# Gathers of key and value pages paced by TensorE's pieces, turned weights later in a slot, last slot's remains later in the gates

## The edit

GpSimd issues the gathers in pairs, and ahead of each pair it waits until TensorE has finished a certain piece of a unit in `PACED`. The 8 pairs of keys wait for pieces 0, 1, 2 of B1, 0, 1, 2 of B2, 0 and 1 of B3. The 8 pairs of values, still behind `s_ktr`, wait for piece 2 of B3 (long done), pieces 0, 1, 2 of the second key unit, 0, 1, 2 of the first value unit, and 0 of the second value unit. The end of a piece is told by a new semaphore `s_pace`, that of a third piece by `s_unit`. In slots 2 to 15 `turn_weights` stands behind step 10 instead of step 7, and ScalarE issues the table load for SiLU ahead of `keep_weights` instead of behind it. In the gates `turn_weights(15)` goes behind gate 2 (was 1), `attend` and `out_y(14)` behind gate 4 (was 3), `turn_x` behind 5 (was 3), `state` behind 8 (was 6), `out_y(15)` behind 11 (was 9); ScalarE evacuates gate 2 ahead of the copy of the last weights.

```diff
--- before.py
+++ after.py
@@ -84,6 +84,7 @@
 N_UNIT = U_DOWN + 4 * KT
 SPLIT = ([U_DT] + [U_B + n for n in range(GROUPS)] + [U_K, U_K + 1, U_V, U_V + 1]
          + [U_SLOT + 2 * t + 1 for t in range(XT)])
+PACED = [U_B + 1, U_B + 2, U_B + 3, U_K + 1, U_V, U_V + 1]
 RING = 5
 SETS = 2
 LAG = 2
@@ -244,7 +245,7 @@
         s_own, s_xo = sem("s_own"), sem("s_xo")
         s_xh, s_xl, s_wh, s_wl = sem("s_xh"), sem("s_xl"), sem("s_wh"), sem("s_wl")
         s_ptab, s_pidx = sem("s_ptab"), sem("s_pidx")
-        s_kpg, s_vpg = sem("s_kpg"), sem("s_vpg")
+        s_kpg, s_vpg, s_pace = sem("s_kpg"), sem("s_vpg"), sem("s_pace")
         s_cumw, s_out = sem("s_cumw"), sem("s_out")
         s_h0in, s_hdo = [sem(f"s_h0in{n}") for n in range(4)], [sem(f"s_hdo{n}") for n in range(4)]
         s_kh, s_kl, s_qh, s_ql = sem("s_kh"), sem("s_kl"), sem("s_qh"), sem("s_ql")
@@ -383,6 +384,7 @@
 
             def all_tokens(u, b0, between=()):
 
+                paced = u in PACED
                 i_split = SPLIT.index(u)
                 pe.wait_ge(s_wl, i_split + 1)
                 order = [(k, n) for n in range(3) for k in range(KT)]
@@ -392,6 +394,8 @@
                                 k == KT - 1)
                     if i == len(order) - 1:
                         op.then_inc(s_unit, 1)
+                    elif paced and k == KT - 1:
+                        op.then_inc(s_pace, 1)
                     for f in between:
                         f(i)
 
@@ -643,7 +647,7 @@
                 def between(i):
                     if i == KT - 1 and t == 0:
                         slot_zero_b0()
-                    if i == (KT - 1 if t > 1 else KT + 4) and t:
+                    if i == (KT + 2 if t > 1 else KT + 4) and t:
                         pe.wait_ge(s_zg, t + 1)
                         turn_weights(t - 1)
                     if i == KT + 5 and t == 0:
@@ -689,16 +693,17 @@
                 if n == 3:
                     pe.wait_ge(s_ab, XT)
                 out_units(O_GATE + n, [U_GATE + n], xo[:, :, 4:CW])
-                if n == 1:
+                if n == 2:
                     pe.wait_ge(s_xw, 2 * last)
                     turn_weights(last)
-                if n == 3:
+                if n == 4:
                     attend(last)
                     out_y(last - 1)
+                if n == 5:
                     turn_x(last)
-                if n == 6:
+                if n == 8:
                     state(last)
-                if n == 9:
+                if n == 11:
                     out_y(last)
             pe.wait_ge(s_pvc, XT)
             for n in range(KT):
@@ -959,8 +964,8 @@
                     store_state(t - 2)
                 load_state(t)
                 if t:
+                    act.preload_act_table_set("silu_and_others")
                     keep_weights(t - 1)
-                    act.preload_act_table_set("silu_and_others")
                     slot_silu(t - 1)
                 act.wait_ge(s_zg, t + 1)
                 fn(hT[:, t, :], hT[:, t, :], ACT.Silu).then_inc(s_zs, 1)
@@ -985,9 +990,10 @@
 
             gate(0)
             gate(1)
+            gate(2)
             keep_weights(last)
             slot_silu(last)
-            for n in range(2, 2 * KT):
+            for n in range(3, 2 * KT):
                 gate(n)
             store_state(last)
             act.wait_ge(s_rms, 1)
@@ -1369,14 +1375,24 @@
             ts(pidx[:, :], ptab[:, :], 128.0, cst[:, C_ROW:C_ROW + 1], ALU.mult, ALU.add).then_inc(s_pidx, 1)
             pool.wait_ge(s_pidx, 1)
 
-            def load_pages(cache, s):
+            def piece_done(n):
+
+                unit, piece = divmod(n, 3)
+                if piece < 2:
+                    pool.wait_ge(s_pace, 2 * unit + piece + 1)
+                else:
+                    pool.wait_ge(s_unit, PACED[unit] + 1)
+
+            def load_pages(cache, s, first):
                 for n in range(PAGES):
+                    if n % 2 == 0 and first + n // 2 >= 0:
+                        piece_done(first + n // 2)
                     pool.indirect_dma_start(out=page[:, n, :], out_offset=None, in_=cache,
                                             in_offset=bass.IndirectOffsetOnAxis(ap=pidx[:, n:n + 1], axis=0)).then_inc(s, 16)
 
             pool.wait_ge(s_xl, KT)
             pool.wait_ge(s_xo, 16)
-            load_pages(cache_k, s_kpg)
+            load_pages(cache_k, s_kpg, 0)
 
             def keep_tail(i, ct):
                 pool.wait_ge(s_raw, i + 1)
@@ -1385,7 +1401,7 @@
             pool.wait_ge(s_dt, 11)
             pool.dma_start(cum_scr, dtu[:, 0:OWN]).then_inc(s_cumw, 16)
             pool.wait_ge(s_ktr, 8)
-            load_pages(cache_v, s_vpg)
+            load_pages(cache_v, s_vpg, 8)
             for n in range(GROUPS):
                 pool.wait_ge(s_rawc, n + 1)
                 copy(tail[:, 20 + n, :], rawc[:, n, OWN:OWN + NTAIL]).then_inc(s_tail, 1)
```

## The program it belongs to

```python
proj = x @ w_in                                    # z, xBC, dt, q, k, v, gates
xbc, conv_state = causal_dwconv(xbc, conv_prev, conv_w, conv_b)
y, h_last = ssd_scan(xs_h, dt, a, bm, cm, ssm_h0)  # Mamba-2 branch, 32 heads
y = gated_rms_norm(y + xs_h * d_skip, z, ssm_norm_w)
ssm_out = y @ w_ssm_br
# stick-breaking attention: prompt over 1024 keys, decode over 2048 cached keys in 16 pages
attn_out = attend(q, k, v, sb_logit_bias) @ w_attn_br
mixed = sigmoid(g_ssm) * ssm_out + sigmoid(g_attn) * attn_out
x = layer_norm(ALPHA * x + mixed @ w_out)
x = layer_norm(ALPHA * x + square(relu(x @ w_up)) @ w_down)
```

## Where the time went without the edit

| | us |
|---|---|
| median of 3 runs | 730.58 (713.67 to 738.8) |
| the profiled execution's own time | 713.46 |
| its span, slowest core (7) | 711.6 |
| spans of cores 0 to 3 | 694.4, 690.9, 692.5, 694.2 |
| spans of cores 4 to 7 | 699.6, 709.7, 703.7, 711.6 |
| TensorE busy, core 7 | 678.0 (95%) |
| VectorE, ScalarE, GpSimd busy | 348.4, 302.9, 189.1 |

### Profiler output for the unedited kernel

One profiled execution on the slowest core, in us unless ns is written; L12 is line 12 of the kernel. 1 busy time (PEld: TensorE's weight loads), 2 busy tenths in 40 slices (PEclk: granted clock), 3 DMA queues, 4 the chain that ended last, 5 costly groups with the idle time before them and its releaser, 6 DMA issues.

```text
span 711.6 us, 12842 instructions; the slowest of 8 cores (690.9 to 711.6 us)
## 1 busy us (share of the span) xinstructions
PE 678.0 (95%) x5326; PEld 653.8 (92%) x5326; DVE 348.4 (49%) x547; ACT 302.9 (43%) x512; POOL 189.1 (27%) x309
## 2 busy tenths in 40 slices
PE   7988999699999999999999999998999999999995
PEld 7988988699989999999899999997999989999995
DVE  5347742105577778787777777786102030000003
ACT  4236413103477776767676777766110021110002
POOL 0180006203024433334333444434200102220000
PEclk9998999699999999999999999999999999999999
DMA  8741363205202222222222122228988867889810
GB/s 253 251 147 46 94 204 104 72 3 185 77 19 74 79 78 75 76 78 78 78 75 55 43 73 78 78 75 252 349 286 289 293 236 243 291 289 301 299 62 31
DMA packets 36026, 102.66 MB, mean 144 GB/s; under 512 B 4832, under 2 KB 12416, under 8 KB 35968
## 3 DMA queue, kind: packets, MB, share of 16 engines
q1 hardware_dynamic: 29248, 94.47, 40.8%
q0 software_dynamic: 2112, 5.27, 2.3%
q10 hardware_dynamic: 4608, 2.10, 1.0%
HBM read 98.83 MB, written 2.99 MB: 143 GB/s over the span
## 4 chain that ended last, share of the span: by engine, by line
PE 50%; DVE 25%; ACT 15%; issue 7%; DMA 2%; SPq 0%; ACTq 0%; DVEq 0%
PE PS L680 27%; ACT work L747 10%; DVE xs L1048 10%; PE PS L380 6%; PE PS L382 5%; DVE work L1228 5%; PE PS L381 5%; DVE work L1219 3%; ACT L967 3%; PE PS L407 2%; DVE xs L1045 2%; DMA work<-x 1%; DVE big L1243 1%; ACT xown L747 1%; DMA ring<-w 1%
## 5 line engine op out<-in xcount | busy, mean ns | idle before, releaser
L380 PE MATMUL PS<-xh,wh 128*128 128x342 f32 x600 | 199.9, 333 | 8.7 <-issue 7.1
L382 PE MATMUL PS<-xh,wl 128*128 128x342 f32 x600 | 194.1, 323 | 2.8 <-issue 2.6
L381 PE MATMUL PS<-xl,wh 128*128 128x342 f32 x600 | 194.4, 324 | 1.7 <-issue 1.7
L747 ACT ACTIVATE work<-work 128x1024 f32<-128x1024 f32 (+5 forms) x83 | 77.7, 943 | 152.0 <-DVE work L1338 109.6
L380 PEld LDWEIGHTS PS<-xh,wh 128*128 128x128 f32 x600 | 115.1, 192 | 10.5 <-issue 8.7
L381 PEld LDWEIGHTS PS<-xl,wh 128*128 128x128 f32 x600 | 115.1, 192 | 4.4 <-issue 4.4
L382 PEld LDWEIGHTS PS<-xh,wl 128*128 128x128 f32 x600 | 115.1, 192 | 3.0 <-issue 3.0
L1048 DVE SCALAR_TENSOR_TENSOR xs<-raw,convp_sb,xs 128x1028 f32<-128x1028 f32 x60 | 83.1, 1385 | 2.1
L1357 DVE SCALAR_TENSOR_TENSOR work<-work,PS 128x129 f32<-128x129 f32 x8 | 2.3, 290 | 111.1 <-PE PS L680 111.1
L407 PE MATMUL PS<-xo,ring 128*128 128x129 f32 (+1 forms) x448 | 53.6, 275 | 0.0
L407 PEld LDWEIGHTS PS<-xo,ring 128*128 128x128 f32 x448 | 51.8, 191 | 0.4 <-issue 0.4
(11 more groups left out here) (201 smaller groups left out, 1055.8 us busy)
## 6 DMA issues: line engine op xcount, KB each, us to landing
ring<-w SPq DMA_DIRECT2D x92, 512.0 KB, 5.3
late<-w SPq DMA_DIRECT2D x72, 512.0 KB, 5.4
work<-x SPq DMA_DIRECT2D x4, 513.0 KB, 8.5
big<-x SPq DMA_DIRECT2D x4, 513.0 KB, 14.0
big<-cum_scr SPq DMA_DIRECT2D x16, 128.0 KB, 4.3
kT_v<-h ACTq DMA_DIRECT2D x16, 64.0 KB, 2.2
hl<-hlast POOLq DMA_DIRECT2D x16, 64.0 KB, 2.5
hd<-kT_v ACTq DMA_DIRECT2D x16, 64.0 KB, 2.0
```

The source lines that it names most:

```text
L380: mm(out, w_hi, hi, start=start, stop=False)
L381: mm(out, w_hi, lo, start=False, stop=False)
L382: return mm(out, w_lo, hi, start=False, stop=stop)
L747: return nc.scalar.activation(out, in_, f, **kw)
```

## Timing with the edit

New time over old: 0.971, so faster.

The changed kernel takes 694.66 us in the median of 10 executions, the kernel before, beside it, 732.91 us in the median of 10. Compared over undisturbed executions the ratio is 0.971, with a 95% interval of 0.969 to 0.974. The profiled execution took 694.31 us, 2.7% less than the one profiled before (713.46).

A forecast was written before the change was run, and what follows sets the result against it. Pauses beside gathers cost core 7 21.0 us; without them core 0 is slowest at 694.4, its slots bound by VectorE's and ScalarE's loop. 694.4 - 0.5 - 3.0 = 690.9, plus 1.9 around it: 693 us; range 688 to 718, own range 690 to 698.

The forecast's parts named there:

- The pauses go: Paced gathers end TensorE's idle pauses in both gather stretches: 21.0 us gained on core 7, 17.2 us of the metric.
- The rival of pauses that stay: TensorE's pauses at the gathers stay as they are despite pacing: 710.0 us, chance 0.18.
- that of half of them: TensorE's pauses at the gathers shrink by half, as a pair still brings some: 699.5 us, chance 0.17.
- a backlog of gathers that builds up: Core 7's pauses begin 11 us after the values' series starts and end with it, so they look like a backlog.
- The rival against it, that the cause sits in the die: Argument for unchanged pauses (710.0 us, chance 0.18): die 1 has them and die 0 not, with the same gathers.
- third rival: Pauses follow the time over which gathers are spread, 63.7 us at half cost, 31.5 us: 720.5 us, chance 0.08.
- Pages in time: Last value gather issued at 136.1 us, landed at 139.1, read at 142.33: 3.2 us to spare.
- The 5 us more: Estimate for the last pair of value gathers, if descriptors wait for VectorE's port; TensorE would wait 2 us. Not expected.
- Turned weights: In the slots, moved three steps later: gain 0 to 0.6 us, taken 0.5; 0.4 us a pair then waited at `turn_x`.
- Last slot: In the gates, later places for the last slot's remains remove waits of 1.24 and 1.76 us: 3.0 us taken.
- The sum: Whole kernel: 694.4 - 0.5 - 3.0 = 690.9 us of span, with 1.9 us around it 693 us.

The follow-up runs named there:

- Experiment 1: The changed kernel without its gates on GpSimd, 16 gathers back to back again; profiled execution 710.75 us, median of four 713.94 us.
- experiment 4: The changed kernel with the gathers of keys back to back and only those of values paced; median 702.63 us.
- experiment 8: The changed kernel without its gates and with all gather indices pointing at page 0; profiled execution 717.82 us.
- experiment 10: The changed kernel with turned weights back at step 7 and the table load behind the copy; median 694.63 us beside 695.3 of the changed kernel.
- experiment 12: The changed kernel itself, run again beside other kernels on the same chip; median 695.3 us, lowest 693.81.
- first two groups: The twelve follow-up kernels ran in three groups of four, each group on another chip; these are the first two of them.

## Looking back

### Why the prediction was right, and where it missed

The forecast was 693 us (own range 690 to 698); the profiled execution took 694.31 and the median is 694.66. Step by step:

- *The pauses go.* Taken at 0 of 21.0 us left; measured 0: no issue wait on any core, and landmarks equal to within 0.02 us. (They contain the semaphore increments, for which the forecast gave a bound of 12 x 0.06 us that no row backs: they cost nothing that shows.) Experiment 1 shows that the gates did it. The rival of pauses that stay (710.0 us) and that of half of them (699.5) fell by it.
- *Why they go.* I called it a backlog of gathers that builds up. That was argued, and the runs show only a part of it: the row has to be long (sixteen gathers bring pauses, eights are at the edge, fours and pairs free), the earliest pause ends 11 us after its start and on many cores it comes later, up to 22 us, each series counts for itself (experiment 4), and of the kinds tried it must be indirect gathers, for plain copies just as long, or GpSimd busy still longer, cause none. That a queue of gathers fills, I haven't measured. What inside the chip holds TensorE stays open; no row names a releaser. The pauses of core 1 in experiment 8 end at 49.75, 51.24, 51.98, 53.41 and 54.87 us, steps of some 0.74 us or twice that.
- *The rival against it, that the cause sits in the die.* It was half true: one die of each chip pays and the other doesn't, and which one it is changed with the chip (experiment 8 and its group). But on that die the series is still what sets it off. Whether core 0 is a core "that never builds it up", as the forecast took it, no row shows: it issues as many gathers in a row and lies on the die that doesn't pay. The step held, but that argument for it wasn't tested, and why that die is spared stays open.
- *Slower by spreading.* 63.7 us of paced gathers were to cost half of their time in the third rival, 720.5 us. They cost nothing: spread over time, with the row broken, the gathers bring no pause.
- *Pages in time.* The last value gather was expected at 136.1 and came at 136.34; there was no wait before the product. In the values' stretch, where VectorE does little, the last gather took 0.95 us, and none of the 32 took over 1.84 us on any core. The 5 us more that the prediction drew as an estimate from the Trainium skill ("SBUF — State Buffer", section "SBUF: two separate sides") weren't seen.
- *Turned weights.* This term was mis-sized: 0.5 us taken, 0.1 measured (0.3 on core 7; bound 0 to 0.6). That the wait would come back before `turn_x` was right; it is 0.6 us in the mean and not 0.4. What I overlooked is the next gate: TensorE comes to gate 0 earlier and there waits 0.51 us for ScalarE's copy, and in experiment 10, where TensorE comes later, it doesn't. I take it that this copy hangs on the loop of VectorE and ScalarE and not on TensorE.
- *Last slot.* 3.0 us taken, 3.2 measured.
- *The sum.* 690.9 us of span was forecast, 692.5 came. Core 0's measured stretch shrank by 553.55 - 550.30 = 3.25 us, and it started at the same time (130.45 against 130.44), but behind the last variance sum it took 692.5 - 680.75 = 11.75 us where it had taken 694.4 - 683.99 = 10.41. The 1.3 us at the end aren't the edits' doing: the changed kernel again (experiment 12) has 9.97 us there on core 0, and over the cores this tail is 8.9 to 10.4 us before, 9.2 to 11.8 in the profiled execution after and 9.0 to 10.4 in experiment 12. Nor was core 0 bound to be the slowest: in experiment 12 it is core 5, at 694.1 us, and core 0 ends at 688.8. That the total came within 1.7 us of the forecast has this scatter in it; the terms above are what was tested.

### What to carry over

Compare cores before engines: a program that is the same on all cores and 17 us longer on one has a loss that no dependence explains, and landmarks on both cores price it. Where a trace shows such pauses beside a long row of indirect gathers from GpSimd, the row is worth breaking by gates on something the matmuls pass anyway, provided the last one still lands in time; four in a row did as well as two. A wait moved behind more work is gained only up to the next wait on the same loop.

### What I hadn't expected of the hardware

TensorE stood for up to 2.6 us at a time with nothing to wait for while indirect gathers ran in a row for over 11 us (core 1 in experiment 8), 15 us in all there, and its granted clock then fell to 0.50. Plain copies of as many bytes in 17 to 18 us, 32 in a row, did nothing of the kind. The die that pays was cores 4 to 7 in the first two groups and cores 0 to 3 in the third. What ties a row of gathers to TensorE, and why one die is spared, no run here shows.
